# A hybrid diffusion backbone on eight cores: the entry of the RG-LRU rearranged over four engines

## The edit

- In `dve_attn` the call `dve_xlb(dve, l, 0)` now stands in the last unit, behind the evacuations of its two banks and ahead of its reciprocal; the call in `dve_lru` is gone.
- `pe_early` is split in `pe_early_gate` (G) and `pe_early_branch` (P). In round 0 G of the first early piece goes ahead of the three gate products, P stays behind them. The other rounds are as before.
- `pe_lru` sets the counter of the bank pairs to 0, so the local convolution takes banks (0,1) in both layers.
- ScalarE's tanh of G in round 0 waits for `attn_ok` of the last unit, as `fg` lies on `rd` and `ob`.
- GpSimd's taps 0 and 1 wait for VectorE's P of the first early piece of round 0, taps 2 and 3 for that of rounds 2 and 3 (beside the wait for the convolution that used the buffer before), and the weight issue for ("win", l, 4) goes ahead of taps 2.

```diff
-    def pe_early(pe, l, it):
+    def pe_early_gate(pe, l, it):
         n, th = it // 2, it % 2
         wv = pe_weights(pe, ("fa", l, n // 2))
-        o = 12 * (n % 2)
         ps = pe_bank(pe, ("G", l, it, 0), 6)
         for kc in range(8):
-            ins = pe.matmul(ps, wv[:, o + kc, :], hT[:, kc, tsl(th)], start=(kc == 0), stop=(kc == 7))
+            ins = pe.matmul(ps, wv[:, 12 * (n % 2) + kc, :], hT[:, kc, tsl(th)], start=(kc == 0), stop=(kc == 7))
         ins.then_inc(grp, ("G", l, it, 0))
+
+    def pe_early_branch(pe, l, it):
+        n, th = it // 2, it % 2
+        wv = pe_weights(pe, ("fa", l, n // 2))
         pe.wait_ge(attn_ok, (l, 3, th))
         ps = pe_bank(pe, ("P", l, it, 0), 7)
...
     def pe_lru(pe, l):
+        banks.i = 0
         pe_local_conv(pe, l, 0)
         for c in range(4):
             f = f_its(c)
-            pe_gates(pe, l, c, GATES[0:3])
-            pe_early(pe, l, f[0])
+            if c == 0:
+                pe_early_gate(pe, l, f[0])
+                pe_gates(pe, l, c, GATES[0:3])
+                pe_early_branch(pe, l, f[0])
+            else:
+                pe_gates(pe, l, c, GATES[0:3])
+                pe_early(pe, l, f[0])
             pe_gates(pe, l, c, GATES[3:4])
...
     def act_early(act, l, c, i):
         it, n = f_its(c)[i], f_its(c)[i] // 2
         act.wait_ge(grp, ("G", l, it, 0))
+        if c == 0:
+            act.wait_ge(attn_ok, (l, 3, 1))
...
                     dve.tensor_copy(ob[own, :], ps[own, :]).then_inc(by_dve, group)
+                if (c, th) == (3, 1):
+                    dve_xlb(dve, l, 0)
                 dve.wait_ge(rd_ok, (l, c, th, 1))
                 dve.reciprocal(rd, rd).then_inc(rd_ok, (l, c, th, 2))
...
-        dve_xlb(dve, l, 0)
         for c in range(4):
             dve_input(dve, l, c)
...
     def pool_taps(pool, l, c):
-        if c == 0:
-            pool.wait_ge(pv_done, (l, NT - 1, 1))
-            pool.wait_ge(ld["stk"], 0)
+        pool.wait_ge(ld["stk"], 0)
+        pool.wait_ge(by_dve, ("P", l, f_its(c if c >= 2 else 0)[0], 0))
         if c >= 2:
             pool.wait_ge(grp, ("cc", l, c - 2))
...
         pool_use(pool, ("fa", l, 1))
+        pool_use(pool, ("win", l, 4))
         pool_taps(pool, l, 2)
-        pool_use(pool, ("win", l, 4))
         pool_taps(pool, l, 3)
```

More of the change, by code:

```diff
@@ L700, in pe_early @@
         for kc in range(4):
-            ins = pe.matmul(ps, wv[:, o + 8 + kc, :], attnT[:, kc, tsl(th)], start=(kc == 0), stop=(kc == 3))
+            ins = pe.matmul(ps, wv[:, 12 * (n % 2) + 8 + kc, :], attnT[:, kc, tsl(th)], start=(kc == 0), stop=(kc == 3))
         ins.then_inc(grp, ("P", l, it, 0))
         w_end[wpos[("fa", l, n // 2)]] = ("P", l, it, 0)
+    def pe_early(pe, l, it):
+        pe_early_gate(pe, l, it)
+        pe_early_branch(pe, l, it)
     def pe_lru(pe, l):
+        banks.i = 0
         pe_local_conv(pe, l, 0)
```

## The program it belongs to

```python
proj = h @ lp['w_in']
q, k, v, xb, xc = jnp.split(proj, IN_SPLITS, axis=-1)
xb = _dwconv(xb, lp['lru_conv_w'], lp['lru_conv_b'], LRU_CONV // 2)        # width 4
attn = _attend(...)                                # softmax with a sink logit, banded or over all keys
# RG-LRU, for d in (forward, backward):
r = sigmoid(xb @ lru_wa[d] + lru_ba[d]); i = sigmoid(xb @ lru_wx[d] + lru_bx[d])     # block diagonal
log_a = -LRU_C * softplus(-lru_lambda[d]) * r
h = scan(exp(log_a), sqrt(-expm1(2 * log_a)) * (i * xb))                   # lru = h_fwd + h_bwd
conv = silu(LN(_dwconv(a * sigmoid(g), 31 taps)))  # a, g = split(xc)
proj_b = einsum(stack([attn, lru, conv]), w_branch)
gates = sigmoid(h @ w_merge + b_merge)
y = sum_b(gates_b * proj_b) @ w_out
```

## Baseline

| | |
|---|---|
| median of 3 runs | 1325.98 us |
| profiled execution | 1325.0 us |
| its span, core 4, the slowest | 1323.3 us |
| spans of the 8 cores | 1317.1 to 1323.3 us |
| mean granted TensorE clock, core 4 | 0.952 |
| PE, DVE, ACT, POOL busy | 88%, 62%, 53%, 16% |
| chain that ended last | PE 72%, DVE 11%, issue 6%, DMA 5%, ACT 5% |

### One profiled run, no edit

How to read it: one execution, slowest core, us unless ns; L and a number is a source line. 1 busy time by engine, 2 the same in 40 slices (tenths; PEclk the granted TensorE clock), 3 DMA queues, 4 the chain that set the end, 5 groups by cost and what they waited for, 6 DMA issues and landing times.

```text
span 1323.3 us, 18896 instructions; the slowest of 8 cores (1317.1 to 1323.3 us)
## 1 busy us (share of the span) xinstructions
PE 1166.5 (88%) x6469; PEld 534.9 (40%) x6578; DVE 823.7 (62%) x1155; ACT 699.0 (53%) x842; POOL 210.6 (16%) x239
## 2 busy tenths in 40 slices
PE   3398869989997999999997987998999799999994
PEld 3243324434443344444443343443444234444443
DVE  2284866757645888871279675765754778876144
ACT  2127857756236665442363785784524666553254
POOL 1411010100000133340014101100000023333000
PEclk9598979989998999999999998999999889999997
DMA  9999933460973066667068991445195325643003
GB/s 213 157 137 231 146 55 62 101 124 1 182 169 64 7 112 107 99 84 120 0 112 106 240 157 36 89 87 108 24 207 121 64 35 105 114 80 66 0 1 127
DMA packets 66892, 134.00 MB, mean 101 GB/s; under 512 B 11568, under 2 KB 46960, under 8 KB 62960
## 3 DMA queue, kind: packets, MB, share of 16 engines
q0 software_dynamic: 45328, 94.51, 45.4%
q1 hardware_dynamic: 21472, 38.28, 10.0%
HBM read 203.22 MB, written 14.71 MB: 165 GB/s over the span
## 4 chain that ended last, share of the span: by engine, by line
PE 72%; DVE 11%; issue 6%; DMA 5%; ACT 5%; DVEq 0%; ACTq 0%; POOLq 0%
PE ps L135 71%; DVE sb_xT L144 4%; ACT sb_arena L141 3%; DMA sb_wsl<-w_in_ext 3%; DVE sb_arena L144 2%; DMA sb_wsl<-w_mod 1%; ACT L141 1%; DVE sb_arena L156 1%; DVE sb_arena L162 1%; DVE sb_xT L150 1%; DMA sb_wsl<-wts 1%; DVE sb_arena L150 1%; PE ps L138 1%; DVE sb_arena L159 1%; DVE sb_arena L147 0%
## 5 line engine op out<-in xcount | busy, mean ns | idle before, releaser
L135 PE MATMUL ps<-sb_hT,sb_wsl 128*128 128x512 bf16 x2690 | 620.2, 385 | 29.7 <-DMA sb_wsl<-w_in_ext 9.7
L135 PEld LDWEIGHTS ps<-sb_hT,sb_wsl 128*128 128x128 bf16 x2752 | 271.4, 99 | 366.5 <-issue 55.8
L150 DVE SCALAR_TENSOR_TENSOR sb_arena<-ps,sb_vecs,sb_arena 128x1020 f32<-128x1020 f32 x176 | 220.2, 1273 | 50.4 <-ACT sb_arena L141 50.1
L141 ACT ACTIVATE sb_arena<-ps,sb_vecs 128x1024 f32<-128x1024 f32 x104 | 123.5, 1189 | 160.6 <-PE ps L135 77.1
L141 ACT ACTIVATE sb_arena<-sb_xT 128x512 bf16<-128x512 f32 x128 | 73.3, 621 | 131.4 <-DVE sb_xT L150 113.6
L135 PE MATMUL ps<-sb_arena 128*128 128x512 bf16 (+7 forms) x591 | 115.6, 339 | 17.9 <-DVE sb_arena L156 12.2
L141 ACT ACTIVATE sb_arena<-ps,sb_hbm 128x512 f32<-128x512 f32 x96 | 65.6, 688 | 117.5 <-PE ps L135 111.6
L150 DVE SCALAR_TENSOR_TENSOR sb_xT<-ps,sb_der,sb_xT 128x512 f32<-128x512 f32 x64 | 47.8, 749 | 127.7 <-PE ps L135 122.7
L168 POOL DMA_DIRECT2D sb_wsl<-wts x63 | 35.1, 557 | 512.9 <-PE ps L135 512.7
L144 DVE TENSOR_TENSOR sb_xT<-sb_xT,sb_arena 128x512 f32<-128x512 f32 x160 | 103.7, 686 | 20.7 <-ACT sb_arena L141 14.1
L141 ACT ACTIVATE sb_arena<-ps 128x512 f32<-128x512 f32 (+4 forms) x140 | 87.3, 643 | 46.7 <-PE ps L135 37.8
(11 more groups left out here) (113 smaller groups left out, 1239.1 us busy)
## 6 DMA issues: line engine op xcount, KB each, us to landing
sb_wsl<-wts POOLq DMA_DIRECT2D x30, 1024.0 KB, 9.7
sb_wsl<-w_mod POOLq DMA_DIRECT2D x24, 1024.0 KB, 19.3
sb_wsl<-wts POOLq DMA_DIRECT2D x24, 768.0 KB, 11.1
sb_upad<-sb_confT SPq DMA_DIRECT2D x128, 71.3 KB, 2.4
xk<-sb_xT SPq DMA_DIRECT2D x16, 512.0 KB, 19.8
sb_xT<-xk SPq DMA_DIRECT2D x16, 512.0 KB, 13.0
sb_arena<-wts POOLq DMA_DIRECT2D x8, 704.0 KB, 13.0
sb_wsl<-wts POOLq DMA_DIRECT2D x8, 704.0 KB, 7.9
```

The source lines that it names most:

```text
L135: return Ins(self.e and self.e.matmul(out, lhsT, rhs, start=start, stop=stop))
L141: return Ins(self.e and self.e.activation(out=out, in_=in_, func=func, **kw))
L150: return Ins(self.e and self.e.scalar_tensor_tensor(out=out, in0=in0, scalar=scalar, in1=in1, op0=op0, op1=op1))
```

## Timing with the edit

The kernel now needs 0.8% less time.

The changed kernel takes 1314.84 us, the median of 4 runs (1314.28 to 1317.56), against 1326.03 (1325.54 to 1326.12, 4 runs) before on the same chip: a ratio of 0.992, 95% interval 0.9903 to 0.9938. Two further measurements of the same kernel gave 0.9915 (0.9901 to 0.9929) and 0.9912 (0.9898 to 0.9927), so it is 0.8 to 0.9% faster, and no interval reaches 1. Some executions of either kernel run with a lower granted clock on one die and take 1% to 13% longer; the ratios, and the medians and means of the tables here, are over the others. The profiled execution took 1315.11 us with a span of 1313.2. Its slowest core is core 3, where it was core 4 before.

The account below looks back on a forecast made before the run. TensorE was taken to bound the kernel, waiting on VectorE's attention tail. Gains of 15.5 us less 4.4 for the clock give 11.1: 1325.0 to 1313.9, plus 1.0 for the median, 1314.9; range 1310.0 to 1320.0.

Parts of the forecast that it names:

- main term: Entry of round 0 on TensorE: P(0) starts earlier in both layers, together 15.5 us.
- P(0), queue by queue: Walk through VectorE's and TensorE's queues at the entry: P(0) 8.4 us earlier in layer 0, 7.1 in layer 1.
- Bank 7 as the new releaser: P(0) waits for `sb_modT`, which empties bank 7, and starts at 182.9 in layer 0 and 806.6 in layer 1.
- The taps: GpSimd's taps leave VectorE's attention multiplication: 1.64 us in layer 0, 1.57 in layer 1; 0 lost in their new place.
- ScalarE's wait at 0: ScalarE's new wait for `attn_ok` ahead of the tanh of G(0): 0 to 0.3 us per layer, taken as 0.
- The clock: TensorE's clock falls at the entry, slowing P(0) and part of the GLU matmuls: 2.2 us lost per layer, 4.4 together.
- The stretch at 99 us: TensorE from 99.0 to 102.4, taken as like the new entry: ended in a clock fall, back only after 7 us.
- Later spells and start at 0: Later slow spells on TensorE were entered at 0, though they might move by a microsecond or so either way.
- A: Clock does not fall at the entry, the whole 15.5 us is gained: 1310.5 us; chance 0.15.
- B: Slow spell as long as layer 1's before, 4.35 us lost per layer, 6.8 us gained: 1319.2 us; chance 0.13.
- C: Entry gains, but ScalarE or VectorE gives it back in round 0 or at its end: 1326 us; chance 0.07.
- D: G(0) waits for late weight tile fa0, P(0) 11 and 12.2 us late: 1349 us; chance 0.05 with other losses.

Follow-up runs that it names:

- e4: Changed kernel with the first operation of `dve_mod_b`, which empties bank 7, put behind the cast and ahead of the last reciprocal: 1312.3 us, ratio 0.9896.
- e2: Changed kernel with GpSimd's taps waiting for the last values matmul as before, and the weight issue behind taps 2 again: 1318.6 us, ratio 0.9941.
- e7: Changed kernel with the cast back behind `dve_mod_b`, taps, banks and order of G(0) as changed: 1322.9 us, ratio 0.9980.
- e1: The changed kernel measured again with no edit: 1315.5 us, ratio 0.9915.
- e9: The changed kernel measured again with no edit, beside the last group of experiments: 1313.4 us, ratio 0.9912.
- e3: Changed kernel with the third gate product of round 0 computed six times, to fill TensorE's idle: 1313.7 us, ratio 0.9903.
- e5: Changed kernel without the reset of the bank counter, so layer 1's local convolution takes banks 4 and 5 again: 1318.6 us, ratio 0.9942.
- e6: Changed kernel with G(0) behind the three gate products again: 1311.9 us, ratio 0.9898.
- e12: Changed kernel with both the first operation of `dve_mod_b` ahead of the last reciprocal and G(0) behind the gates: 1312.3 us, ratio 0.9900.

## Afterwards

### Why the prediction was right, and where its terms were not

The time was forecast at 1314.9 and is 1314.84. The direction and the mechanism of the main term were right; that the number is hit within 0.1 us is luck, as its terms were off by more and cancelled. On the slowest core the span fell by 10.1 us and not by 11.1, and the profiled execution took 1315.1 where 1313.9 was forecast; the 1.0 us that I added from the profiled execution to the median made up for it, and the median of after lies 0.3 below its profiled execution.

- **P(0), queue by queue: right.** On core 3 of after the cast starts 0.73 behind the last copy's start, the reciprocal 0.61 behind the cast, `sb_modT` 5.58 behind the copy (4.98 + 0.61 forecast). Core against core the entry is 8.36 and 7.09 us shorter, where I had 8.4 and 7.1. What I did not see is that core 4, the only one I worked from, was before the one with the largest V to P(0) in layer 0 (19.88 of 18.62 to 19.88): the mean gain there is 7.67. The half clock reached G(0) on some cores more than on others, and that part of the gain is one of the clock.
- **Bank 7 as the new releaser: right**, 2.89 us in every entry, and e4 shows that P(0) waited for nothing but the bank.
- **The taps: right.** 1.6 us per layer at P(0) (e2), and hidden in the new place; what the old place brings beside that in slow spells behind S (e2) was not in the forecast. Rounds 1 to 3 stay dense: 73.75 of 73.81 us busy on core 3, in the columns of the earlier trace rows:

```profile
202.69:276.50 73.81, 73.75 (x482) 32.83 (x483) 48.43 (x61) 56.40 (x57) 6.61 (x7) 1.00 0.46 89
```

- **ScalarE's wait at 0: right.** The tanh of G(0) starts at 184.29, directly behind the three gate tanh, and `attn_ok` had come at 183.3.
- **The clock: mis-sized.** I took 2.2 us lost per layer, 4.4 in all. A spell costs at most 1.7 us behind P(0) in the changed kernel, and 8 of the 16 entries have one: 1.24 and 0.37 us on the mean, 1.69 and 1.30 on core 3. G(0) and the gates ran at 1.00, not at half clock as I allowed for. The stretch at 99 us that I reasoned from was a poor likeness: there the engine was busy 1.36 us of 3.40; at the entry core 3 of after was busy 6.08 of 10.40 and kept its clock until the dense part began. The upper bound of 3.5 us was wide by a factor of two.
- **Later spells and start at 0: wrong the other way.** On the mean 0.72 us came in before V of layer 0, 0.78 between the layers, 0.42 behind, and on the slowest cores 0.73, -0.72 and 2.35, the last with the new fall at 819. The program did not change in the first stretch, where the engine waits for the input's DMAs, so I take 0.72 there for the scatter of a start; before has 170.88, and the runs of experiments 170.58 (e7) to 172.38 (e4). What is no scatter is the slow spell behind S, 1.69 us on core 3: before had none on 16 entries, the changed kernel has 2, 3 and 2, some 0.5 us per core, a term that the prediction had at 0. The rest of the 1.9 does not come again: in e1 and e9 the mean core is 12.8 and 12.9 us shorter than before, with 13.2 and 13.0 at the entries. The Trainium skill, TensorE: Matmul & The Clock Gate, "Part 1: The HAM clock gate", has the gate run free of the work, and by that rule I named such shifts beside the sum without entering them; e1, with the same program and other cores slow, agrees. Still, how many spells come behind S depends on the program, as the last column of the table shows.
- The two errors, -2.8 us at the entries (1.6 for 4.4) and +1.9 elsewhere, and the 0.6 by which the mean entry gained less than core 4's, cancel to 0.2 us of the span.

Of the rivals, A (15.5 us, 1310.5) is half of what happened, as 8 of the 16 entries have no slow spell behind P(0). e3 is its case on all 16, and it still takes 1313.7, as on 8 of them the clock falls behind S. B, C and D did not occur: the longest P(0) to S is 19.03, VectorE and ScalarE gave nothing back, and G(0) waited for a copy and not for its tile.

By parts, each taken back alone from the changed kernel: the cast ahead of the reciprocal 7.6 us at the entries (e7), the bank pair 6.1 (e5; without it the cast turns against itself in layer 1), GpSimd's taps 2.3 with the spells, 3.2 at P(0) (e2), the gate first -1.3 (e6). They add up to 14.7 us, more than the 13.2 of the whole, since cast and bank pair need each other. The version with bank 7 emptied early is the best of those measured, at 1310.7 to 1312.3 us, its mean core 15.4 to 15.9 us below before where the changed kernel has 12.8.

### What to carry to other kernels

When an engine finishes one stage and feeds the next, put what the other engines wait for ahead of its long operation, and then look what else it held by being late: here a bank (4, 5) in front of it and a bank (7) behind it, of which the change saw the first and left the second. Where slack cannot be removed, let it lie ahead of work that is itself in slack and not directly ahead of the dense part, since the clock falls for the idle and is paid for in the work that follows; but look at the waits further on too, since in e3, e4 and e6 part of what was saved this way came back as a slow spell behind the next wait. And work a prediction from several cores: the slowest one is partly the slowest because of what the change removes.

### What the runs showed that was not expected

A fall of the clock costs a quantity that repeats: P(0) to S in the three profiles of the changed kernel is 17.33 or 17.34 us without one and 18.64 to 19.03 with one, and once, with two of them in e2, it was 20.29; S to the next convolution is 16.40 or 18.09. The same 2.06 us wait for ScalarE is followed by a fall on some entries and on others not: on none of 16 before and in e12, on 2 or 3 in the changed kernel, on 12 in e2. The wait is the same in all of them, so what lies ahead of it decides with it; which pattern brings the fall was not tested and stays open. And emptying PSUM with one operand there goes on at full rate (0.75 and 0.68 us in e2) beside a GpSimd multiplication, while a VectorE product of two SBUF operands beside one takes 1.6 us longer.
